# Row sums of a modulation vector: ten of twelve weight chunks moved from the attention into the projections

**Profiler page.** How to read it: one execution, slowest core, us unless ns; L and a number is a source line. 1 busy time by engine, 2 the same in 40 slices (tenths; PEclk the granted TensorE clock), 3 DMA queues, 4 the chain that set the end, 5 groups by cost and what they waited for, 6 DMA issues and landing times.

```text
span 2777.2 us, 35683 instructions
## 1 busy us (share of the span) xinstructions
PE 2492.1 (90%) x14398; PEld 1975.2 (71%) x14398; DVE 1613.9 (58%) x3307; ACT 859.1 (31%) x1493; POOL 873.8 (31%) x787
## 2 busy tenths in 40 slices
PE   8999998898887787879899967799999999999999
PEld 7676565676444444468674556799999888888888
DVE  5247567552100000054536999899999876777775
ACT  3125333332000000033422248633333333333332
POOL 0003322001000100010001259655555565656662
PEclk9999999999999999969899978899999999999999
DMA  6635211235999999842004106799999999999995
GB/s 228 246 112 235 91 46 46 94 152 211 418 423 421 421 423 421 338 156 92 31 34 189 36 20 232 272 385 353 358 347 341 368 363 362 387 372 390 381 387 197
DMA packets 155097, 720.59 MB, mean 259 GB/s; under 512 B 15464, under 2 KB 30736, under 8 KB 125744
## 3 DMA queue, kind: packets, MB, share of 16 engines
q1 hardware_dynamic: 92096, 492.25, 45.0%
q0 software_dynamic: 62832, 226.00, 21.2%
HBM read 660.64 MB, written 57.16 MB: 258 GB/s over the span
## 4 chain that ended last, share of the span: by engine, by line
PE 52%; DVE 26%; DMA 13%; ACT 4%; issue 3%; POOL 2%; SPq 0%; POOLq 0%; DVEq 0%; ACTq 0%
DMA arena<-w 8%; PE psum L3383 7%; PE psum L1656 5%; DVE rounded L3462 5%; DVE arena L3513 5%; PE psum L442 4%; PE psum L2721 4%; PE psum L2186 4%; DMA arena<-v_rows,arena 3%; PE psum L971 3%; PE psum L3372 3%; PE psum L1663 2%; DVE arena L3498 2%; PE psum L3320 2%; POOL arena L3309 2%
## 5 line engine op out<-in xcount | busy, mean ns | idle before, releaser
L3383 PEld LDWEIGHTS psum<-rounded,rounded 128*128 128x128 f32 x3072 | 456.5, 190 | 30.4 <-issue 14.2
L3383 PE MATMUL psum<-rounded,rounded 128*128 128x320 f32 x3072 | 468.3, 313 | 11.0 <-DVE arena L3506 7.0
L3372 PEld LDWEIGHTS psum<-rounded,rounded 128*128 128x128 f32 x2880 | 425.1, 189 | 15.6 <-issue 6.7
L3372 PE MATMUL psum<-rounded,rounded 128*128 128x320 f32 x2880 | 431.4, 311 | 0.4 <-DVE rounded L3462 0.4
L3309 POOL DMA_INDIRECT arena<-u_rows,arena x192 | 288.9, 1505 | 243.6 <-DVE arena L3513 139.6
L1656 PE MATMUL psum<-arena 128*64 128x256 f32 x2048 | 257.6, 415 | 79.9 <-issue 53.0
L3401 ACT ACTIVATE rounded<-arena 128x1024 fp32r<-128x1024 f32 x248 | 255.8, 1049 | 226.8 <-PE psum L3383 162.3
L3309 POOL DMA_INDIRECT arena<-v_rows,arena x192 | 257.3, 1340 | 167.1 <-DVE arena L3524 55.6
L3462 DVE TENSOR_TENSOR rounded<-arena,rounded 128x1024 fp32r<-128x1024 f32 x248 | 302.6, 1220 | 7.0 <-ACT rounded L3401 5.4
L1656 PEld LDWEIGHTS psum<-arena 128*64 128x64 f32 x2048 | 182.9, 150 | 166.2 <-issue 115.1
L1779 DVE COPY arena<-psum 128x256 f32<-128x256 f32 x32 | 13.6, 425 | 441.3 <-PE psum L1706 441.3
(11 more groups left out here) (460 smaller groups left out, 3651.1 us busy)
## 6 DMA issues: line engine op xcount, KB each, us to landing
arena<-w SPq DMA_DIRECT2D x96, 2048.0 KB, 28.9
arena<-v SPq DMA_DIRECT2D x64, 1024.0 KB
arena<-uT SPq DMA_DIRECT2D x60, 1024.0 KB
arena<-wada SPq DMA_DIRECT2D x12, 2048.0 KB
arena<-wp SPq DMA_DIRECT2D x10, 2048.0 KB
arena<-gd SPq DMA_DIRECT2D x30, 640.0 KB
xb<-arena SPq DMA_DIRECT2D x1, 12032.0 KB, 48.8
gd<-arena SPq DMA_DIRECT2D x11, 1024.0 KB, 11.7
```

The costliest lines, as they stand in the source:

```text
L3372: ins = pe.matmul(PS[:, b, 0:DT], w[:, x, k, :], hv[:, y, :], k == 0 and i == 0, k == 7 and i == 2)
L3383: ins = pe.matmul(PS[:, b, 0:DT], w[:, y, x, :], gg[:, z, :], x == 0 and i == 0, x == 7 and i == 2)
```

**Starting point.**

- median of 3 runs: 2781.6 us (2778.36 to 2783.21)
- profiled execution, its own time: 2779.04 us
- its span in the profile: 2777.2 us
- PE busy: 2492.1 us (90%)
- DVE busy: 1613.9 us (58%)
- ACT busy: 859.1 us (31%)
- DMA, mean: 259 GB/s
- granted PE clock over the span: 0.943

**Task.**

```python
x = first_block(x, ...)           # proj = u @ w_in; y_a = stick_breaking(...); dsa_attention; hier_moe
# second_block:
cond = jax.nn.silu(c)             # (1, 1024)
mod = cond @ w_ada[l] + b_ada[l]  # w_ada: 1024 x 6144; mod: 6144 values
sh1, sc1, g1, sh2, sc2, g2 = jnp.split(mod, 6, axis=-1)
h = rms_norm(x, norm1_g[l]) * (1.0 + sc1[:, None]) + sh1[:, None]
...
```

**Modification.**

`w_ada` chunks 0 to 9 are no longer loaded whole. SP loads them in 80 pieces of 128x512 (256 KB), the first of a chunk into one of two sum buffers, the other seven into one of four row buffers. DVE makes the 80 row operations in the projection stage (`mod_steps`), some after each chunk's evacuation; PE makes the columns of a chunk (`mod_columns`) after a named projection chunk, into PSUM bank 7, which is set apart for them, so that other banks are renumbered. Two chunks, 10 and 11, are still loaded whole and summed in the heads, one DVE operation after each of 16 weight tiles; their columns are made after the last head. The zero fills of two DRAM buffers (`zeros_sp`), which stood in the projections' load queue, come after the loads of the attention.

```diff
+    EARLY = 10
+    MOD_SUM = [at(o_qi + 512 * i, 512) for i in range(2)]
+    MOD_ROW = [at(x, 512) for x in (o_qi + 1024, o_qi + 1536, OW, OW + 5 * TK)]
...
+    KA_BANK, QA_BANK, VA_BANK, QB_BANK = (0, 2, 4, 0), (6, 2, 3, 4), (5, 0, 1, 6), (3, 4, 5, 1)
+    MOD_AT = {5: 0, 7: 1, 8: 6, 10: 7, 12: 8, 15: 9}
+    MOD_STEPS = {1: 2, 2: 2, 3: 2, 4: 4, 5: 4, 6: 4, 7: 4, 8: 4, 9: 4, 10: 4, 11: 4, 12: 4, 13: 4}
...
     def proj_sp(sp):
-        for p, free in ((2, P.dv["split", 3]), (3, P.dv["split", 7]), (4, P.pe["vm"])):
-            if p == 4:
-                zeros_sp(sp)
-            sp.wait_ge(*free)
-            fetch(sp, p % 2, (p % 2) * RING, A["wp1"][p], "wp1", p)
+        def mod_pieces(a, b):
+            for n in range(a, b):
+                c, k = n // 8, n % 8
+                src = A["wada"][c][:, 512 * k:512 * k + 512]
+                if k == 0:
+                    if c > 1:
+                        sp.wait_ge(*P.pe["mod", c - 2])
+                    sp.dma_start(out=MOD_SUM[c % 2], in_=src).then_inc(*d_mod_sum[c % 2]("piece", c))
+                else:
+                    x = 7 * c + k - 1
+                    if x > 3:
+                        sp.wait_ge(*P.dv["mod", (x - 4) // 7, (x - 4) % 7 + 1])
+                    sp.dma_start(out=MOD_ROW[x % 4], in_=src).then_inc(*d_mod_row[x % 4]("piece", x))
+
+        mod_pieces(0, 5)
+        sp.wait_ge(*P.dv["split", 3])
+        fetch(sp, 0, 0, A["wp1"][2], "wp1", 2)
+        mod_pieces(5, 13)
+        sp.wait_ge(*P.dv["split", 7])
+        fetch(sp, 1, RING, A["wp1"][3], "wp1", 3)
+        mod_pieces(13, 58)
+        sp.wait_ge(*P.pe["vm"])
+        fetch(sp, 0, 0, A["wp1"][4], "wp1", 4)
+        mod_pieces(58, 62)
         sp.wait_ge(*P.dv["split", 11])
         fetch(sp, 1, RING, A["wp1s"], "wp1s")
+        mod_pieces(62, 8 * EARLY)
         sp.wait_ge(*P.dv["split", 15])
         fetch(sp, 0, 0, A["wp1"][5], "wp1", 5)
...
+        def mod_columns(c):
+            pe.wait_ge(*P.dv["mod", c, 7])
+            for k in range(4):
+                ins = pe.matmul(PS[:, 7, 4 * c + k:4 * c + k + 1], MOD_SUM[c % 2][:, 128 * k:128 * k + 128], ONE[:, 0:1], True, True)
+            ins.then_inc(*P.pe("mod", c))
...
+            if j in MOD_AT:
+                mod_columns(MOD_AT[j])
...
         for j in range(4):
-            claim(4 + j)
+            claim(VA_BANK[j])
...
+            if j:
+                mod_columns(1 + j)
         pe.wait_ge(*P.dv["ur"])
...
         ins.then_inc(*P.pe("vm"))
-        bank[0] = P.dv["vm"]
+        mod_columns(5)
+        bank[2] = P.dv["vm"]
...
+        def mod_steps(count):
+            for _ in range(min(count, 8 * EARLY - done[0])):
+                c, k = done[0] // 8, done[0] % 8
+                done[0] += 1
+                total = MOD_SUM[c % 2]
+                if k == 0:
+                    dv.wait_ge(*d_mod_sum[c % 2]["piece", c])
+                    dv.tensor_scalar(total, total, SC8[:, 0:1], None, ALU.mult).then_inc(*P.dv("mod", c, 0))
+                else:
+                    x = 7 * c + k - 1
+                    dv.wait_ge(*d_mod_row[x % 4]["piece", x])
+                    dv.wait_ge(*P.dv["mod", c, k - 1])
+                    dv.scalar_tensor_tensor(total, MOD_ROW[x % 4], SC8[:, k:k + 1], total, ALU.mult, ALU.add).then_inc(
+                        *P.dv("mod", c, k))
...
         dv.wait_ge(*N1.dv["out", 7])
+        mod_steps(8)
         for j in (1, 3):
             dv.wait_ge(*P.pe["va", j])
-            dv.tensor_copy(VA[:, j, :], PS[:, 4 + j, :]).then_inc(*P.dv("va", j))
+            dv.tensor_copy(VA[:, j, :], PS[:, VA_BANK[j], :]).then_inc(*P.dv("va", j))
+            mod_steps(16 if j == 1 else 6)
         dv.tensor_copy(UR.rearrange("p k (r m) -> p k r m", r=8),
...
         dv.tensor_tensor(pair(CKT), PS[:, 2:4, 0:264], pair(RN), ALU.mult).then_inc(*P.dv("ckt"))
-        rotate("kr", pair(KR), PS[:, 6:8, 0:264], 128, TK, 0, KR)
+        mod_steps(80)
+        rotate("kr", pair(KR), PS[:, 0:2, 0:264], 128, TK, 0, KR)
...
             if h < 7:
-                claim(3 * i + 2)
-                for c in range(c0, c1):
-                    pe.wait_ge(*S.dv["ada", c])
-                    for k in range(4):
-                        ins = pe.matmul(PS[:, 3 * i + 2, 4 * (c - c0) + k:4 * (c - c0) + k + 1],
-                                        ada_at(c)[:, 0, 128 * k:128 * k + 128], ONE[:, 0:1], False, True)
-                    ins.then_inc(*S.pe("ada", c))
-                bank[3 * i + 2] = S.dv["mod", h]
...
+        claim(5)
+        for c in (10, 11):
+            pe.wait_ge(*S.dv["ada", c, 7])
+            for k in range(4):
+                ins = pe.matmul(PS[:, 5, 4 * (c - 10) + k:4 * (c - 10) + k + 1], late_sum(c)[:, 0, 128 * k:128 * k + 128],
+                                ONE[:, 0:1], True, True)
+        ins.then_inc(*S.pe("ada"))
...
                 for kt in range(4):
                     weights_dv(dv, h + 1, kt)
-                    sums(dv, 3)
-                c0, c1 = ada_done(h - 1) if h else 0, ada_done(h)
-                dv.wait_ge(*S.pe["ada", c1 - 1])
-                dv.tensor_tensor(MOD[:, 4 * c0:4 * c1], PS[:, 3 * (h % 2) + 2, 0:4 * (c1 - c0)],
-                                 VEC[:, V_BADA + 4 * c0:V_BADA + 4 * c1], ALU.add).then_inc(*S.dv("mod", h))
+                    if h > 1:
+                        sums(dv, 1)
```

More of the change, by code:

```diff
@@ L262, in build @@
     QBN = at3(o_qlat, 4, T)
-    ZERO = at(o_ckv, 512)
+    ZERO = at(o_kmb + 3584, 512)
+    assert o_kmb + 4096 <= O_XT
     CAP = 64
@@ L270, in build @@
     d_in, d_tab, d_zero, d_rot, d_gain = (dma_counter(x) for x in ("in", "tables", "zero", "rotated", "gains"))
+    d_mod_sum = [dma_counter(f"mod_sum{i}") for i in range(2)]
+    d_mod_row = [dma_counter(f"mod_row{i}") for i in range(4)]
     d_columns = [dma_counter(f"columns{i}") for i in range(4)]
@@ L293, in zeros_sp @@
     def zeros_sp(sp):
-        sp.wait_ge(*N1.dv["zero"])
+        sp.wait_ge(*S.po["zeros"])
         n0 = NX * CAP * 2 // 128
@@ L323, in norm1_pe @@
             for i, (a, w) in enumerate(FULL):
-                pe.matmul(PS[:, 6 + i, 0:w], ONE, SQ[:, k, a:a + w], k == 0, k == 7).then_inc(*N1.pe("sum", k, i))
+                pe.matmul(PS[:, 5 + i, 0:w], ONE, SQ[:, k, a:a + w], k == 0, k == 7).then_inc(*N1.pe("sum", k, i))
     def norm1_ac(ac):
@@ L340, in norm1_dv @@
         gain = vec_gain(V_MIX)
-        dv.memset(ZERO, 0.0).then_inc(*N1.dv("zero"))
         dv.wait_ge(*N1.po["meta"])
@@ L354, in mean_dv @@
         for i, (a, w) in enumerate(FULL):
-            dv.tensor_scalar(RN[:, a:a + w], PS[:, 6 + i, 0:w], 1.0 / 1024, EPS, ALU.mult, ALU.add).then_inc(
+            dv.tensor_scalar(RN[:, a:a + w], PS[:, 5 + i, 0:w], 1.0 / 1024, EPS, ALU.mult, ALU.add).then_inc(
                 *(N1.dv("mean") if i else N1.dv()))
@@ L399, in proj_sp @@
     def proj_sp(sp):
-        for p, free in ((2, P.dv["split", 3]), (3, P.dv["split", 7]), (4, P.pe["vm"])):
-            if p == 4:
-                zeros_sp(sp)
-            sp.wait_ge(*free)
-            fetch(sp, p % 2, (p % 2) * RING, A["wp1"][p], "wp1", p)
+        def mod_pieces(a, b):
[21 more added lines that the diff above has]
+        mod_pieces(58, 62)
         sp.wait_ge(*P.dv["split", 11])
         fetch(sp, 1, RING, A["wp1s"], "wp1s")
+        mod_pieces(62, 8 * EARLY)
         sp.wait_ge(*P.dv["split", 15])
         fetch(sp, 0, 0, A["wp1"][5], "wp1", 5)
[L409 to L413, removed]
         sp.wait_ge(*P.pe["chunk", 20])
-        fetch(sp, 2, 2 * RING, A["wada"][2], "wada", 2)
+        fetch(sp, 2, 2 * RING, A["wada"][10], "wada", 10)
         sp.wait_ge(*P.dv["kin"])
@@ L444, in project @@
             ins.then_inc(*P.pe("chunk", j))
-        bank[6] = bank[7] = N1.dv["mean"]
+            if j in MOD_AT:
+                mod_columns(MOD_AT[j])
+        bank[5] = bank[6] = N1.dv["mean"]
         for j in range(4):
-            project(j, 2 * j, FULL, 0)
-            bank[2 * j] = bank[2 * j + 1] = P.dv["ka", j]
+            project(j, KA_BANK[j], FULL, 0)
+            bank[KA_BANK[j]] = bank[KA_BANK[j] + 1] = P.dv["ka", j]
         for j in range(4):
-            project(4 + j, j, XONLY, META)
-            bank[j] = P.dv["qa", j]
+            project(4 + j, QA_BANK[j], XONLY, META)
+            bank[QA_BANK[j]] = P.dv["qa", j]
         pe.wait_ge(*ring[0]["wp1", 2])
@@ L456, in proj_pe @@
         for j in range(4):
-            claim(4 + j)
+            claim(VA_BANK[j])
             for k in range(8):
-                ins = pe.matmul(PS[:, 4 + j, :], UT[:, k, META + 128 * j:META + 128 * j + 128], w[:, k, :], k == 0, k == 7)
+                ins = pe.matmul(PS[:, VA_BANK[j], :], UT[:, k, META + 128 * j:META + 128 * j + 128], w[:, k, :], k == 0, k == 7)
             ins.then_inc(*P.pe("va", j))
-            bank[4 + j] = (P.dv if j % 2 else P.ac)["va", j]
+            bank[VA_BANK[j]] = (P.dv if j % 2 else P.ac)["va", j]
+            if j:
+                mod_columns(1 + j)
```

(82 more changed lines are left out.)

**Predicted.** PE and DVE together were taken to bind the heads, PE alone the projections. Minus 15 us in the attention and plus 15 in the projections cancel, perhaps with slight gain: 2779 us, range 2768 to 2790.

**Effect.** Slower: a run takes 0.56% more time than it did.

The kernel after takes 2794.94 us (median of 13 runs, 2779.15 to 2805.79), the kernel before 2779.42 us beside it: a ratio of 1.0056, 95% interval 1.0037 to 1.0075. It is slower by about 15.5 us. The prediction was no change, 2779 us, with a range up to 2790 us.

A forecast was written before the change was run, and what follows sets the result against it.

The forecast's parts named there:

- The other 74 sums fit beside PE's blocks: Projections: DVE's sums other than the six after the last values run beside PE's matmul blocks, at no cost stated.
- the last eight sums and the weight load behind them: End of the projections: these may cost 0.5 to 1 us.
- The gap before `vm`: Projections, after the last values: six sums, 4.5 us, and about a microsecond's wait grow PE's gap from 1.4 to about 7 us.
- The clock: Projections: in the slower case, the clock drops after the new stall, costing 2 us more; a slower result had chance 0.20.
- The columns' price: Projections: nine chunks' columns cost PE 9 x 0.97 = 8.7 us; the tenth chunk's hide in a stall.
- The attention's gain: Attention: heads fall to 12.3 to 12.8 us; net minus 15 us, give or take 5, after 1.9 us of late columns.
- the forecast's way to a slower end: Heads bound by the chain from scores through ACT, DVE and POOL gain only 9 us; with a clock drop, 2789 us; slower 0.20.

**Why the prediction was wrong.**

The kernel became 0.56% slower (1.0037 to 1.0075), about 15.5 us, where no change was forecast. (The first head below is the start of the scores of head 1, where the projections end: 204.82 us before, 249.35 us after.) The main cause is the order of the work in the projections: PE stands still where the new columns, or a copy, wait for sums that DVE makes just then, and its clock falls around these waits. Moving the columns of three chunks one projection chunk later, with nothing else changed, brought the kernel back to a ratio of 1.0005 (0.9985 to 1.0025) to the kernel before; moving one copy on DVE ahead of the sums as well brought it to 0.9971 (0.9957 to 0.9985).

- **"The other 74 sums fit beside PE's blocks": this step failed.** It set the amount of DVE's work against DVE's idle time and found room. It did not ask when PE needs the result. The columns of `w_ada` chunks 6, 7 and 8 stood in PE's order directly behind projection chunks 8, 10 and 12, and each needed four sums that DVE makes only after it has evacuated that same chunk. So PE waited 4 us three times, 11.9 us in all; no wait of that kind was in the sum. Put one chunk later, the same columns waited for nothing, and the first head started 19.7 us earlier. For the last eight sums and the weight load behind them 0.5 to 1 us was allowed; PE waited 2.0 us there.
- **The gap before `vm`: seen, and mis-sized a little.** The forecast was a gap growing from 1.4 to about 7 us, from six sums (4.5 us) and about one microsecond of waiting for a late piece. PE stood still for 8.5 us, with a chunk's columns ahead of that. The six sums and 1.1 us of waiting for pieces came as forecast; left out was that DVE came late to the last values: PE had them ready at 98.73 us, and DVE, still at the sixteen sums placed before them, began to copy them at 101.39 us. Between those sixteen sums DVE had waited 5.0 us for pieces of `w_ada`, 1.5 us at the longest. Without these waits it would have been done about 2 us before the values, an estimate from these figures. The trace shows a piece of 256 KB landing 3.3 us (median) after its issue in this stretch. The Trainium skill's page "DMA: Bandwidth & Descriptors" (section on the anatomy of one DMA) fits 2.0 us plus bytes at 436 GB/s, which would be an estimate of 2.6 us here, for DMAs issued from GpSimd; the 3.3 us measured here, for loads issued by SyncE, decides. The copy `UR` needed none of those sums: made before them it took away the whole gap, and the first head started 12.6 us earlier.
- **The clock: named as a 2 us risk, and slower matmuls cost 11.5 us.** In the projections PE was busy 22.9 us longer (203.75 against 180.84). The ten chunks' columns are 11.4 us of that; the other 11.5 us are the old matmuls, running longer. The granted clock of the stage fell from 0.98 to 0.91. The block after the 8.5 us gap took 9.50 us instead of 7.13 (granted clock 0.77 from 108.2 to 118.5 us), and 48 matmuls behind two of the 4 us waits took 12.87 and 13.80 us (0.87 and 0.80). With the copy first and the columns of three chunks later these waits were gone, the blocks were back at 6.97 and 11.23 us, and of the 11.5 us 2.1 were left, with the same loads and sums beside PE. The Trainium skill's page "TensorE: Matmul & The Clock Gate" (part 1) says that the clock has two levels and that idleness lowers it and activity releases it; these rows agree.
- **The columns' price: nearly right.** 8.7 us net were forecast for nine chunks on PE's path, 0.97 us each; ten took 11.4 us in the slowed stage and 10.6 us, 1.06 us each, with the three chunks' columns later and the copy first.
- **The attention's gain: right in kind, too small.** 15 us net were forecast, from heads of 12.3 to 12.8 us. The heads take 11.4 us, the stage 88.5 us instead of 113.5, and 1.9 us of late columns follow: 23 us net. The 25.0 us are 11.6 us of columns, 6.6 us in which PE had stood still (106.89 us busy of 113.53, then 88.46 of 88.48), and 6.8 us by which the remaining 345 matmuls run shorter. The last term stood at nothing in the forecast, which read PE's busy time without the columns as work that stays; the granted clock of that stage was 0.92, and in the new heads it is 1.00. That ACT, DVE and POOL would bind the heads, the forecast's way to a slower end, did not come true.

The sum then is: first head 44.5 us later, of which 21.4 us more idle PE, 11.4 us columns, 11.5 us slower matmuls and 0.2 us of a later start; attention 25.0 us shorter; late columns 1.9 us. That makes 21.3 us at the end of the attention. The medians say 15.5 us (10.3 to 20.8). The profiled executions are 17.1 us apart (2794.3 against 2777.2), and in them the difference to 21.3 us lies in the last stage, whose length varies by 12 us between traces of equal values; nothing in the first 1,796 us accounts for it. Whether the last stage gives some of the delay back was not tried, so this part stays open. With the loads, sums and columns of the ten early chunks left out altogether the first head starts at 205.06 us, as before. So everything that the projections lost belongs to the new work: 30 of the 44 us came back with its order, by the columns of three chunks made later and the copy made first, and 14 us stay with it, 10.6 us of them the columns.

**What to carry to other kernels.**

When work is moved into the idle time of an engine that runs beside the bottleneck, room on that engine is not enough: look at each place where the bottleneck engine consumes a result, and ask whether its producer can have made it by then. Putting the consumer one block later cost nothing that the trace shows and took away 19.7 us here; likewise, an old small operation that the bottleneck needs goes ahead of the new filler, not behind it. And read "busy" together with the granted clock: at 0.92 in the old heads 6.8 us of it were slack that the better fed engine gave back, and at 0.91 in the new projections 9.4 of the 11.5 us of slower matmuls went when the waits ahead of them went.

**What was not expected of the hardware.**

A wait of 4 us on TensorE cost more than itself: with the columns of three chunks made later three waits, 11.9 us, went, and the first head came 19.7 us earlier. Of the rest 7.1 us are PE's busy time in the projections (203.75 against 196.61 us), matmuls and columns running shorter at a granted clock of 0.93 instead of 0.91 over the stage (a chunk's eight column instructions took 0.79 us at the full clock and 1.86, 1.66 and 1.05 us behind the three waits). And the zero fills, which keep the DMA engines at a share of 0.97 to 1.05 beside three of the heads, did not slow them: PE was busy throughout, the clock was 1.00, and a head took 11.34 us beside the fills (DMA share 0.98) as well as behind them (0.10 and 0.00).
